# Two products of a float32 projection as one matmul of 512 columns, in the later projections of a layer

### What does this kernel compute?

```python
merged = gates[:, :, 0] * (y_ssd @ w_ssd_branch) + gates[:, :, 1] * (y_fox @ w_fox_branch)
h = h + merged @ w_out
h = h + memory_cross_attention(rms_norm(h, norm_cross_g), rms_norm(mem, norm_mem_g),
                               w_cross_q, w_cross_kv, w_cross_o)
h = h + moe_ffn(rms_norm(h, norm_ffn_g), w_router, b_router,
                w_expert_in, b_expert_in, w_expert_out, b_expert_out)
```

### What does the change do?

In 22 units (all late ones but cv) the `hi` and `lo` activations, now adjacent in memory, form one moving operand of 512 columns: a first matmul writes `w_hi*a_hi` and `w_hi*a_lo` to the two halves of a bank, and a second one of 256 columns adds `w_lo*a_hi` to the first half. Each output half of the unit now takes a bank of its own, so a unit takes two banks. The two sums are joined in the drain: for ssd, fox, ck and cq ScalarE copies the `lo` half out (`part_drained`), and VectorE adds the main half to it; for out and co VectorE adds both to `hT`. The drain of cq moves from ScalarE to VectorE.

```diff
+    BANKS = {u: (u % 3,) for u in range(NU)}
+    wide_from, wide_banks = unit("ssd", 2), ((1, 2), (6, 7), (4, 5), (0, 1), ...
+    WIDE = {u for u in range(NU) if len(BANKS[u]) == 2}
+    PARTED = {u for u in WIDE if units[u][0] in ("ssd", "fox", "ck", "cq")}
...
+            both = rounded(f"{name}_parts", first, [P, 2, KT, S])
+            splits[name] = [both[:, 0, :, :], both[:, 1, :, :], both]
...
+                            if u in WIDE:
+                                b = BANKS[u][j]
+                                if k:
+                                    mm(ps[:, b, 0:256], w_lo[:, s, k, :], a_hi[:, k, :], start=False, stop=False)
+                                last = mm(ps[:, b, :], w_hi[:, s, k, :], a_both[:, :, k, :], start=(k == 0), stop=(k == KT - 1))
+                                if not k:
+                                    mm(ps[:, b, 0:256], w_lo[:, s, k, :], a_hi[:, k, :], start=False, stop=False)
+                                continue
...
@@ scalar: drain
+                if u in PARTED:
+                    act.wait_ge(w_done, 2 * u + 2)
+                    to = {"ssd": merged, "fox": mtmp, "ck": kxT, "cq": qx}[name]
+                    A(to[:, 2 * n:2 * n + 2, :], ps[:, BANKS[u][0]:BANKS[u][0] + 2, 256:512], ACT.Copy,
+                      scale=X_SCALE if name == "cq" else 1.0).then_inc(part_drained, 1)
+                    return
@@ vector: drain
+                if u in PARTED:
+                    dve.wait_ge(part_drained, parted(u))
...
+                if u in WIDE and name == "ssd":
+                    link(V_.tensor_tensor(merged[:, pair, :], main, merged[:, pair, :], ALU.add))
+                    ins = V_.tensor_tensor(merged[:, pair, :], merged[:, pair, :], gate[:, pair, :], ALU.mult)
+                elif name == "fox":
+                    link(V_.tensor_tensor(mtmp[:, pair, :], main, mtmp[:, pair, :], ALU.add))
+                    link(V_.tensor_tensor(mtmp[:, pair, :], mtmp[:, pair, :], gate[:, 8 + 2 * n:10 + 2 * n, :], ALU.mult))
+                    ins = V_.tensor_tensor(merged[:, pair, :], merged[:, pair, :], mtmp[:, pair, :], ALU.add)
+                elif name == "ck":
+                    ins = V_.tensor_tensor(kxT[:, pair, :], main, kxT[:, pair, :], ALU.add)
+                elif name == "cq":
+                    ins = V_.scalar_tensor_tensor(out=qx[:, pair, :], in0=main, scalar=X_SCALE, in1=qx[:, pair, :],
+                                                  op0=ALU.mult, op1=ALU.add)
+                elif name in ("out", "co"):
+                    link(V_.tensor_tensor(hT[:, pair, :], hT[:, pair, :], rest, ALU.add))
+                    ins = V_.tensor_tensor(hT[:, pair, :], hT[:, pair, :], main, ALU.add)
```

More of the change, by code:

```diff
@@ L85, in unit, with on_act, parted, before_banks @@
         return next(u for u, (a, b, _) in enumerate(units) if (a, b) == (name, n))
-    def drained(u):
-        act = units[u][0] in ON_ACT
-        return act, sum((units[v][0] in ON_ACT) == act for v in range(u + 1))
+    BANKS = {u: (u % 3,) for u in range(NU)}
+    wide_from, wide_banks = unit("ssd", 2), ((1, 2), (6, 7), (4, 5), (0, 1), (6, 7), (4, 5), (0, 1), (6, 7), (4, 5),
+                                             (0, 1), (6, 7), (4, 5), (0, 1), (6, 7), (4, 5), (6, 7), (4, 5), (0, 1),
+                                             (2,), (0,), (1,), (2,), (0, 1), (6, 7), (4, 5), (1, 2))
+    BANKS.update({wide_from + i: banks for i, banks in enumerate(wide_banks)})
+    WIDE = {u for u in range(NU) if len(BANKS[u]) == 2}
+    PARTED = {u for u in WIDE if units[u][0] in ("ssd", "fox", "ck", "cq")}
+    def on_act(u):
+        return units[u][0] in ON_ACT and u not in WIDE
+    def drained(u):
+        act = on_act(u)
+        return act, sum(on_act(v) == act for v in range(u + 1))
+    def parted(u):
+        return sum(v in PARTED for v in range(u + 1))
+    def before_banks(u):
+        out = {}
+        for b in BANKS[u]:
+            earlier = [v for v in range(u) if b in BANKS[v]]
+            if earlier:
+                act, count = drained(earlier[-1])
+                out[act] = max(count, out.get(act, 0))
+        return sorted(out.items())
     SPLIT = {"u": 0, "yssd": 4, "mu": 8, "merged": 12, "u2": 16}
@@ L99, in layer_program @@
     FOX_FILL = {h_: ("gate", h_ + 1) for h_ in range(1, 7)} | {7: ("ssd", 0), 8: ("ssd", 1)}
-    PJ = 3
     with ExitStack() as ctx:
@@ L153, in layer_program @@
         for name, first in (("A", 16), ("B", 18), ("C", 8)):
-            splits[name] = [rounded(f"{name}_{part}", first + j, [P, KT, S]) for j, part in enumerate(("hi", "lo"))]
+            both = rounded(f"{name}_parts", first, [P, 2, KT, S])
+            splits[name] = [both[:, 0, :, :], both[:, 1, :, :], both]
         A_, B_, C_ = splits["A"], splits["B"], splits["C"]
@@ L265, in layer_program @@
         a_hi_ready, a_lo_ready = sem("a_hi_ready"), sem("a_lo_ready")
-        act_drained, dve_drained = sem("act_drained"), sem("dve_drained")
+        act_drained, dve_drained, part_drained = sem("act_drained"), sem("dve_drained"), sem("part_drained")
         consts, dsk_ready = sem("consts"), sem("dsk_ready")
@@ L622, in project @@
                 u = unit(name, n)
[L623 to L626, removed]
+                a_hi, a_lo, a_both = act
+                for act_drains, count in before_banks(u):
+                    pe.wait_ge(act_drained if act_drains else dve_drained, count)
                 def tile_ready(k):
@@ L632, in project @@
                 for j in range(2):
-                    o = ps[:, u % PJ, j * 256:(j + 1) * 256]
+                    o = ps[:, BANKS[u][0], j * 256:(j + 1) * 256]
                     if name in BY_TOKEN:
@@ L753, in _ @@
             pe.wait_ge(y_read, 7)
-            on_act, count = drained(unit("k", 3))
-            pe.wait_ge(dve_drained, count)
+            pe.wait_ge(dve_drained, drained(unit("k", 3))[1])
             pe.wait_ge(act_drained, drained(unit("q", 3))[1])
@@ L819, in _ @@
                         pe.wait_ge(x_exp, 2 * (h - 1))
-                    pe.wait_ge(act_drained, drained(unit("cq", h))[1])
+                    pe.wait_ge(dve_drained, drained(unit("cq", h))[1])
                     for b in range(TB):
@@ L1226, in drain @@
                 u = unit(name, n)
-                if name not in ON_ACT:
+                if u in PARTED:
[4 more added lines that the diff above has]
+                    return
+                if not on_act(u):
                     return
                 act.wait_ge(w_done, 2 * u + 2)
-                bank = ps[:, u % PJ, :]
+                bank = ps[:, BANKS[u][0], :]
                 two = bank.rearrange("p (a b) -> p a b", a=2)
@@ L1237, in drain @@
                     ins = A(qT[:, 2 * n:2 * n + 2, :], two, ACT.Copy, scale=FOX_SCALE)
-                elif name == "cq":
-                    ins = A(qx[:, 2 * n:2 * n + 2, :], two, ACT.Copy, scale=X_SCALE)
                 else:
@@ L1571, in drain @@
                 u = unit(name, n)
-                if name in ON_ACT:
+                if on_act(u):
                     return
-                dve.wait_ge(w_done, 2 * u + 2)
-                bank = ps[:, u % PJ, :]
-                two = bank.rearrange("p (a b) -> p a b", a=2)
                 pair = slice(2 * n, 2 * n + 2)
-                if name == "k":
+                if u in PARTED:
+                    dve.wait_ge(part_drained, parted(u))
+                else:
+                    dve.wait_ge(w_done, 2 * u + 2)
+                if u in WIDE:
+                    first = BANKS[u][0]
+                    main, rest = (ps[:, first:first + 2, 256 * part:256 * (part + 1)] for part in range(2))
+                else:
+                    bank = ps[:, BANKS[u][0], :]
+                    two = bank.rearrange("p (a b) -> p a b", a=2)
+                if u in WIDE and name == "ssd":
[13 more added lines that the diff above has]
+                    ins = V_.tensor_tensor(hT[:, pair, :], hT[:, pair, :], main, ALU.add)
+                elif name == "k":
                     ins = V_.tensor_copy(kT[:, pair, :], two)
-                elif name == "ck":
-                    ins = V_.tensor_copy(kxT[:, pair, :], two)
                 elif name == "v":
@@ L1585, in drain @@
                     ins = V_.tensor_copy(Vx[:, :, 256 * n:256 * (n + 1)], two)
-                elif name == "ssd":
+                else:
                     ins = V_.tensor_tensor(merged[:, pair, :], two, gate[:, pair, :], ALU.mult)
[L1588 to L1592, removed]
                 ins.then_inc(dve_drained, 1)
```

### What does the profiler show before the change?

The page is one execution under the profiler, slowest core; times in us unless marked ns, Lnnn a source line. Parts: engine busy times, 40 slices in busy tenths (PEclk is TensorE's granted clock), DMA queues, the critical chain, the costliest instruction groups (busy, mean ns, idle before and its releaser), DMA issues.

```text
span 1342.0 us, 17314 instructions
## 1 busy us (share of the span) xinstructions
PE 1293.5 (96%) x7360; PEld 716.4 (53%) x7360; DVE 423.1 (32%) x803; ACT 326.3 (24%) x533; POOL 39.5 (3%) x66
## 2 busy tenths in 40 slices
PE   7999999999999999999999999999999999999997
PEld 7999999999999333333333333333333333333332
DVE  6765777486453212111121112111111111112111
ACT  5865456555444110100010001000000100000102
POOL 2002210001001000000000000000000000000000
PEclk8999999999999999999999999999999999999999
DMA  7566544559839999999999999999999999999996
GB/s 230 158 204 205 161 144 137 164 182 355 289 120 406 388 429 428 419 434 430 431 430 430 430 435 431 432 434 431 432 433 429 434 431 432 435 430 431 426 426 250
DMA packets 88929, 474.78 MB, mean 354 GB/s; under 512 B 7398, under 2 KB 68998, under 8 KB 70568
## 3 DMA queue, kind: packets, MB, share of 16 engines
q1 hardware_dynamic: 88176, 470.71, 86.3%
q10 hardware_dynamic: 696, 3.24, 0.6%
HBM read 472.86 MB, written 1.07 MB: 353 GB/s over the span
## 4 chain that ended last, share of the span: by engine, by line
PE 71%; DMA 24%; DVE 2%; ACT 1%; issue 0%; ACTq 0%; DVEq 0%
DMA arena<-in_w_expert_in 22%; PE ps L1011 21%; PE ps L1063 13%; PE ps L648 7%; PE ps L649 6%; PE ps L650 6%; PE ps L977 4%; PE ps L957 3%; DVE w_lo L1562 1%; PE ps L969 1%; PE ps L985 1%; DMA w_raw<-in_w_in 1%; PE ps L1039 1%; PE ps L639 1%; PE ps L640 1%; PE ps L641 1%
## 5 line engine op out<-in xcount | busy, mean ns | idle before, releaser
L1011 PE MATMUL ps<-arena 128*64 128x512 f32 x2048 | 462.3, 608 | 25.3 <-DMA arena<-in_w_expert_in 24.9
L1011 PEld LDWEIGHTS ps<-arena 128*64 128x64 f32 x2048 | 148.6, 140 | 331.3 <-issue 290.7
L1904 DVE TENSOR_SCALAR arena<-ps 128x512 f32<-128x512 f32 x32 | 22.1, 692 | 664.8 <-PE ps L1011 664.8
L1063 PE MATMUL ps<-arena 128*64 128x512 f32 x1024 | 227.0, 596 | 0.0
L648 PE MATMUL ps<-A_hi,w_hi 128*128 128x256 f32 x576 | 166.5, 289 | 5.4 <-DVE A_lo L1518 3.3
L1562 DVE TENSOR_TENSOR w_lo<-w_raw,w_hi 128x1024 fp32r<-128x1024 f32 x120 | 145.1, 1251 | 68.0 <-ACT w_hi L1202 67.8
L649 PE MATMUL ps<-A_lo,w_hi 128*128 128x256 f32 x576 | 164.0, 285 | 0.0
L650 PE MATMUL ps<-A_hi,w_lo 128*128 128x256 f32 x576 | 163.9, 285 | 0.0
L1063 PEld LDWEIGHTS ps<-arena 128*64 128x64 f32 x1024 | 70.6, 137 | 135.5 <-issue 135.4
L1439 ACT ACTIVATE arena<-arena 128x512 f32<-128x512 f32 x32 | 20.1, 629 | 479.2 <-DVE arena L1904 479.2
L1202 ACT ACTIVATE w_hi<-w_raw 128x1024 fp32r<-128x1024 f32 x120 | 120.1, 1048 | 37.2 <-DMA w_raw<-in_w_fox_branch 8.4
(11 more groups left out here) (307 smaller groups left out, 1267.5 us busy)
## 6 DMA issues: line engine op xcount, KB each, us to landing
arena<-in_w_expert_in SPq DMA_DIRECT2D x46, 4096.0 KB, 37.4
arena<-in_w_expert_out SPq DMA_DIRECT2D x23, 4096.0 KB, 39.4
arena<-in_w_expert_in SPq DMA_DIRECT2D x27, 2048.0 KB, 17.4
w_raw<-in_w_in SPq DMA_DIRECT2D x32, 1024.0 KB, 5.3
arena<-in_w_expert_out SPq DMA_DIRECT2D x10, 2048.0 KB, 15.3
arena<-in_w_expert_in SPq DMA_DIRECT2D x18, 1024.0 KB, 11.1
arena<-in_w_expert_out SPq DMA_DIRECT2D x16, 1024.0 KB, 20.8
w_raw<-in_w_cross_kv SPq DMA_DIRECT2D x8, 1024.0 KB, 7.7
```

Source lines behind the costliest of these rows:

```text
L1011: last = mm(ps[64 * half:64 * (half + 1), b, :], xg_cols[:, 2 * h + c, s, :], columns[:, :, half, :], start=False, stop=(s + h + c == 3), ...
L1063: last = mm(ps[64 * half:64 * (half + 1), bank, :], cols[:, c, h, :], w[:, at:at + 512], start=(h + c == 0), stop=(h + c == 4))
L1904: V_.tensor_scalar(glu, ps[:, 0, :], LIMIT, None, ALU.min).then_inc(glu_ready, 1)
```

### How long did it take before?

| | |
|---|---|
| time, median of 3 | 1344.01 us (1341.34 to 1346.64) |
| span of the profiled execution | 1342.0 us (the times are of other executions) |
| TensorE (PE) busy | 1293.5 us, 96% |
| VectorE (DVE) busy | 423.1 us, 32% |
| ScalarE (ACT) busy | 326.3 us, 24% |
| one ACT copy, PSUM to SBUF, 128x512 (L1451) | 597 ns |
| stretch 305 to 364 us | PE 59.0 of 59.0 us, DMA share 0.91 |
| stretch 364 to 418 us | PE 53.2 of 54.0 us, DMA share 0.61 |
| stretch 417 to 437 us | PE 19.7 of 20.0 us, DMA share 1.01 |

### What happened to the run time?

The edit hardly moved the run time (+0.43%).

The kernel took 1349.12 us (median of 5, 1348.18 to 1349.68) against 1343.22 us for the kernel before on the same chip (median of 5; the 1344.01 us told ahead is of three of them): ratio 1.0043, 95% interval 1.0028 to 1.0058. It is slower by some 5.8 us. The profiled execution spans 1347.5 us, against 1342.0 us.

A forecast was written before the change was run, and what follows sets the result against it. TensorE was taken to bound the late projections: 4.2 us given back, against losses of 1.8, 0.5 and 0.3 us, left about 1.6 us at cv. The end moving by 1.6 to 3 us gave 1341.5 us, range 1333 to 1347.5.

The forecast's parts named there:

- The price of the pair: Late projections on TensorE: wide matmul plus 256-column partner take 0.336 us against 0.36 us, 8.4 us over 352 triples.
- the fox units are paced by a ring: Fox and ck 0: drain, rounding and next weights' remainder take 6.35 us against TensorE's 5.38; three units lose 1.8 us.
- The mu split behind ScalarE's copy: Before the three ring-paced units: mu split waits behind the new 0.6 us copy, VectorE has one more operation; 0.5 us lost.
- 0.3 us at out 0: At out 0: a further loss of 0.3 us, named alongside the mu split and VectorE's one more operation.
- The 11 units out, ck 1 to 3 and cq give back 4.2 us: After the fox units and ck 0: these 11 units keep the matmul saving of 0.38 us each, 4.2 us.
- 1.6 us ahead at cv: At cv: the lead the kernel was expected to have there, about 1.6 us.
- What is ahead or behind at cv moves the end: From cv on: a lead there moves the DMA queue, full from co to the end; the end moves by 1.6 to 3 us.
- The strongest way to the other side: Fox rings and weight loads sharing the queue in out to cq cost some 5 us more: 1347 us; slower by over 0.5%: 0.07.

### Why was the prediction wrong?

1341.5 us were predicted, 1349.1 us measured, outside the range of 1333 to 1347.5 us and in the other direction. The 0.43% still lie within the 0.5% to either side that were given a chance of 0.71. In what follows, units of TensorE are named by projection and number, in the order ssd 2 and 3, fox 0 to 3, ck 0, out 0 to 3, ck 1 to 3, cq, cv, co; then come the experts.

**The main cause** is where the new ScalarE copy (the `lo` half of a unit's sums, taken out of PSUM) stands in ScalarE's program, and the chain through it and VectorE's added operations that the next weights wait on. With the same matmuls, the same copies and the same VectorE operations, with only ScalarE's order changed so that one split of activations (mu), the rounding of the experts' biases and a square root come before the copies of fox 0, ck 0 and ck 1, the kernel took 1.0015 of the time before (1.0002 to 1.0029), where the change took 1.0043 (1.0028 to 1.0058) and, run again, 1.0049 (1.0032 to 1.0065). With each rounding of a merged pair (the finished fox output of one unit) put behind the next weights as well it took 0.9980 (0.9970 to 0.9989). A part of that last step mends what the kernel before had too, its wait of 1.8 us before fox 2; what the new order is worth without the change wasn't run, so how much of the 0.9980 is due to the wide matmul isn't shown by it. TensorE's waits between ssd 2 and the experts were 3.5 us before, 9.1 us in the change and 2.1 us in the kernel that took 0.9980.

The balance from ssd 2 to the experts, from the traces: 3.3 us saved by the matmuls, and 0.3 us by a wait before fox 1 that is gone; 1.4 us more wait before fox 2, 1.6 us of lowered clock behind it, 0.5 us before ck 0 and out 0, 1.2 us before out 1, 2.5 us before the rows of the inverse norm, 0.3 us behind co. That is 3.9 us lost of the 4.5 us that the traces differ by in this stretch (188.7 against 184.2 us). Most of the other 0.6 us can lie in the waits themselves: in a row the matmuls overlap, and a wait breaks the row. In the kernel before, fox 0 took 6.22 us to the next unit instead of 5.76, with a wait of 0.29 us shown, so a wait costs up to 0.2 us more than it shows (an estimate from these numbers), and the change has four more of them. Another 0.9 us were there at ssd 2 already: 0.3 us between the matmuls before it and its first one, where the trace shows a weight load waiting for VectorE's drain of a PSUM bank, and 0.6 us ahead of the part that the change touches. There the seven traces of the change and of the kernels built on it differ by up to 1.5 us among themselves (ssd 2 begins between 252.30 and 253.81 us), so the 0.6 us tell nothing.

Step by step:

- **The price of the pair: wrong, and the largest error in what was to be gained.** The wide matmul and its 256-column partner were put at 0.336 us by taking 107 of the 120 ns of a 256-column matmul for its columns; no row showed that share. The 0.24 us to the next start that the prediction read for a 512-column matmul, and set aside for a change of operands, gives 0.24 + 0.12 = 0.36 us, no saving at all, and was much nearer: the trace shows 0.35 us. For 22 units that is 3.3 us and not 8.4 us. With the wide matmul alone written back as two narrow ones the kernel took 1.0074 of the time before, 3.4 to 4.2 us more than the change. The Trainium skill, "TensorE: Matmul & The Clock Gate", section "Wait — 56ns, not 53.3ns?", gives the columns over 2.4 GHz plus 2.5 ns between starts at full clock, 216 ns for 512; the trace shows 230 to 240 ns here, and the measurement decides.
- **That the fox units are paced by a ring: right.** The next unit's weights wait for VectorE's drain, ScalarE's rounding of the merged pair and of the weights, and VectorE's remainder. The ring was put at 6.35 us and took 6.12 us (`w_lo` of two following units begins at 291.14 and 297.26 us); before it was 5.39 us (282.18 and 287.57 us), and the added operation of 0.7 us is the difference. In the kernel with ScalarE's three moves, where nothing else delayed them, three units took 6.12, 6.07 and 6.12 us, 1.0 us over three of 5.76. In the change its visible cost was 0.5 us and not 1.8, since fox 2 was late and slow for other reasons.
- **The mu split behind ScalarE's copy: right in kind, too small.** 0.5 us were put down; the wait before fox 2 grew by 1.4 us. The copy doesn't only take 0.6 us, it waits for the end of fox 0, so the mu split began at 271.0 us instead of 269.7, and VectorE's third operation came on top. In the kernel before, a late arrival of weights had held the split until 269.7 us; with the split put before the copy it began at 267.6 us and the wait was 0.7 us, so the copy's place costs 2.5 us of wait.
- **0.3 us at out 0: too small.** The wait there was 0.3 us, and another of 1.2 us came before out 1, by the biases' rounding and VectorE's share of it behind the copy of ck 0.
- **"The 11 units out, ck 1 to 3 and cq give back 4.2 us": this step failed.** They gave 1.7 us by the pair's real price and lost 2.5 us at ck 1, where ScalarE copied ck 1's half before it loaded a table and took the square root of the mean squares. The sum looked at two of the places where a copy stands before other work and not at the third.
- **The clock wasn't in the sum at all.** It fell to 1.2 GHz behind the 3.2 us wait, 1.6 us.
- **The sum itself left a term out.** Of the seven units before out 0 only three are in the ring; the other four were to save 0.38 us each, 1.5 us, and that is in neither the 4.2 nor the 1.6 us ahead at cv. At the measured price it is 0.6 us.
- **What is ahead or behind at cv moves the end: right for what is behind.** From expert 0 to the end the traces before and after take 905 us. A lead is kept less surely: in the kernel that took 0.9980 expert 0 began 3.4 us earlier than before, and from there to the end its trace took 907.1 us.

The strongest way to the other side that had been named, next to the ring (weight loads that share the queue with the experts' pieces, some 5 us, 1347 us) was not it: none of TensorE's waits from 250 to 441 us ends with a DMA, and changing ScalarE's order was enough.

That ScalarE's order is what the change lost most by is measured; how the loss divides among the places is read from traces: neither the kernel with the square root alone moved (1.0043, 1.0025 to 1.0060) nor the one with the other two moves alone (1.0040, 1.0026 to 1.0053) can be told from the change by its time, while the three together come to 1.0015 (1.0002 to 1.0029).

### What carries over to other kernels?

- A drain that is given to an engine for the first time is a wait in that engine's program. Look at what stands behind it in every unit, above all at one-off work (a table load, a split, a rounding), and put it behind whatever another engine needs sooner.
- When two matmuls are made one, take the price of the new form from the starts of such matmuls in a row, and where only one such row is at hand, don't set it aside for a lower price without a second. 24 ns of saving assumed against 10 ns found, over 352 places, was most of the gain hoped for.
- A unit of TensorE must be compared with the whole ring that makes the next unit's weights ready. Here one more 0.7 us operation turned a ring with 0.4 us to spare (5.39 against 5.76 us) into the pace of the stage (6.12 against 5.62 us), and moving one operation out of it was worth 4.7 us, a shorter wait behind the stage included.

### What did the runs show of the hardware that wasn't expected?

- **The lowered clock moves about.** Between 240 and 480 us the kernel before shows none. The change has one stretch of some 3.5 us at 1.2 GHz (around 281 us), the kernel with two of ScalarE's moves has two (305 and 332 us), and those with three moves and with the later rounding have one at 430 and at 426 us, in the router's stage, although the longest wait just ahead of it was 0.3 us. The length of a wait doesn't tell whether the clock falls. After 1.8 us the kernel before kept its clock before fox 2, and the one with two moves lost it before out 1. After 2.5 us before the rows of the inverse norm the change kept it, and the kernel whose wide matmuls were written as two lost it, although that one had kept it after a wait of 3.05 us before fox 2, where the change lost it after 3.2 us. Each stretch cost about 1.6 us, so a wait that is removed can be paid again elsewhere. What decides is open.
- **A weight load and an instruction fewer save 10 ns.** Three rounded matmuls of 256 columns take 0.36 us, one of 512 and one of 256 take 0.35 us. The weight load shows a busy time of 0.19 us in the profile, but it lies beside the matmuls.
